# Four conditioning sums moved to the second layer's attention, and the first layer's attention with normalised probabilities and turned outputs

### What is the reference?

```python
mod = (jax.nn.silu(cond) @ P['ada_w'][l] + P['ada_b'][l])[:, None, :]   # ada_w[l]: 1024 x 6144
sh1, sc1, g1, sh2, sc2, g2 = jnp.split(mod, 6, axis=-1)
h = rms_norm(x, P['norm1_g'][l]) * (1 + sc1) + sh1
... # mixer: layer 1 is even_mixer, layer 2 is diff_mixer
x = x + g1 * out
h = rms_norm(x, P['norm2_g'][l]) * (1 + sc2) + sh2
x = x + g2 * hier_moe(h, P, l)
```

```python
p = jax.nn.softmax(sc, axis=-1).astype(v.dtype)
return jnp.einsum('bhmqk,bkhd->bqhmd', p, v)
...
out = jnp.concatenate([conv_out, o.reshape(b, s, MLA_HEADS * MLA_V)], axis=-1) @ P['ev_w_o'][e]
```

### What does the change do?

Sums 2 to 5 of layer 2's conditioning leave the steps of layer 1's attention and stand at steps 2, 7, 12 and 17 of layer 2's, with their columns three steps later; sum 1 stays. Their weights move in the stream with them, behind those of layer 2's projections.

In layer 1's attention the units go by pairs of heads. VectorE multiplies the exponentials of a unit (128 by 128 or 128 by 384, in place) by the reciprocal of the row sums before TensorE turns them. The product with the values has the values stationary, 64 columns for each of two heads side by side in the array, and the turned probabilities moving, so its output comes out turned, with two heads to a bank; ScalarE copies it (128 by 128) to where the output projection reads it. The division of the output on VectorE and the turning of the four chunks at the end are gone. `scale_router(0)` waits for the last output.

```diff
     return ((n - STATIC) // IN_GROUP, (n - STATIC) % IN_GROUP) if n >= STATIC else (None, None)
-def attention_units(l):
-
-    return [(h, t, m) for h in range(HEADS) for t in range(NT) for m in range((1, 2)[l])]
+def attention_units():
+
+    return [(2 * hp + half, t) for hp in range(HEADS // 2) for t in range(NT) for half in range(2)]
 MAPS = 2
...
     for s in range(PAIRS_OF_MAPS + OUT_LAG):
         def pair(behind):
             return s - behind if 0 <= s - behind < PAIRS_OF_MAPS else None
-        yield pair(0), pair(1), pair(TURN_LAG), pair(OUT_LAG)
+        yield pair(0), pair(1), pair(TURN_LAG), pair(OUT_LAG), DIFF_ADA_AT_STEP.get(s), DIFF_ADA_AT_STEP.get(s - ADA_LAG)
 IN_BLOCKS = [("glu_a", (0, 1)), ("glu_g", (0, 1)), ("glu_a", (2, 3)), ("glu_g", (2, 3)), ("rest", 0), ("rest", 1), ("rest", 2)]
 ADA_AFTER_BLOCK = {1: (0, 2), 2: (0, 3), 3: (0, 4), 4: (0, 5), 6: (1, 0)}
-ADA_AT_STEP = {2 + 5 * i: (1, 1 + i) for i in range(5)}
+ADA_AT_STEP = {2: (1, 1)}
+DIFF_ADA_AT_STEP = {2 + 5 * i: (1, 2 + i) for i in range(4)}
 ADA_LATE = ADA_AFTER_BLOCK[len(IN_BLOCKS) - 1]
 ADA_LAG = 3
...
-    n = len(attention_units(0))
+    n = len(attention_units())
     lag = 2
     for s in range(n + lag + 1):
         def units(behind):
             return [s - behind] if 0 <= s - behind < n else []
-        yield (units(0), units(lag), units(lag + 1), ADA_AT_STEP.get(s), ADA_AT_STEP.get(s - ADA_LAG),
+        yield (units(0), units(1), units(lag), [u // 2 for u in units(lag + 1) if u % 2], ADA_AT_STEP.get(s), ADA_AT_STEP.get(s - ADA_LAG),
                [what for what, at in CONV_AT_STEP.items() if at == s])
...
         else:
             for b in range(12):
                 out.append((("w_qkv", b), ("qkv", b, 2)))
+            for s in sorted(DIFF_ADA_AT_STEP):
+                ada(*DIFF_ADA_AT_STEP[s])
         for b in range(4):
             out.append((("w_o", l, b), ("out", l, 2 * b + 1)))
         out.append(("experts", l))
...
                 return slice(0, P) if t == 0 else slice(P, 4 * P)
             def attention():
-                units = attention_units(0)
+                units = attention_units()
                 is_read(pe, ("qT", 0, HEADS - 1))
                 is_read(pe, ("kT", 0, HEADS - 1))
-                for scores, turned, outs, sums, columns, conv in attention_steps():
+                for scores, normed, turned, outs, sums, columns, conv in attention_steps():
                     for u in scores:
-                        h, t, m = units[u]
+                        h, t = units[u]
                         out = opened(("S", 0, u))
                         keys = keys_of(t)
                         product(out[:, 0:keys.stop - keys.start], [(qT[0:QK, h, tile(t)], kT[0:QK, h, keys])], True)
                     for u in turned:
                         n = 1 if units[u][1] == 0 else 3
                         out = opened(("pT", 0, u))
-                        is_read(pe, ("S", 0, u))
+                        pe.wait_ge(sem("p_normed"), u + 1)
                         turn(out, [pbuf[:, u % 4, tile(j)] for j in range(n)])
-                    for u in outs:
-                        h, t, m = units[u]
+                    for pair in outs:
+                        t = units[2 * pair][1]
                         tiles = [0] if t == 0 else [1, 2, 3]
-                        out = opened(("o", 0, u))
-                        is_read(pe, ("pT", 0, u))
-                        product(out[:, 0:NOPE], [(pTbuf[:, u % 4, j, :], v_e[:, s, NOPE * h:NOPE * h + NOPE]) for j, s in enumerate(tiles)], True)
+                        out = opened(("o", 0, pair))
+                        is_read(pe, ("pT", 0, 2 * pair + 1))
+                        for j, s in enumerate(tiles):
+                            for half in range(2):
+                                h = units[2 * pair + half][0]
+                                mm = pe.matmul(out[NOPE * half:NOPE * half + NOPE, 0:P], v_e[:, s, NOPE * h:NOPE * h + NOPE],
+                                               pTbuf[:, (2 * pair + half) % 4, j, :], start=(j == 0), stop=(j == len(tiles) - 1),
+                                               tile_position=(0, NOPE * half))
+                        mm.then_inc(sem("filled"), 1)
                     if sums:
                         ada_sums(*sums)
                     if columns:
...
                         is_read(pe, ("pT", 1, out_of))
                         product(out[:, 0:DV], [(pTbuf[:, out_of % 4, j, :], v_o[:, s, DV * h:DV * h + DV])
                                                for j, s in enumerate([0] if t == 0 else [1, 2, 3])], True)
+                    if sums:
+                        ada_sums(*sums)
+                    if columns:
+                        ada_columns(*columns)
             def mixer_out(l):
...
                     c = order[k]
                     if l == 0 and c < NCH:
                         pe.wait_ge(sem("conv_out"), 2 * c + 2)
+                    elif l == 0:
+                        is_read(pe, ("o", 0, NT * (c - NCH) + NT - 1))
                     else:
-                        is_read(pe, ("oT", l, c - NCH if l == 0 else c))
-
-                if l == 0:
-                    is_read(pe, ("o", 0, NT * HEADS - 1))
-                    for j in range(NCH):
-                        turn(opened(("oT", l, j)), [o_e[:, t, P * j:P * j + P] for t in range(NT)])
-                else:
+                        is_read(pe, ("oT", l, c))
+
+                if l:
                     for j in range(KD):
                         pe.wait_ge(sem("o_normed"), j + 1)
                         turn(opened(("oT", l, j)), [o_o[:, t, P * j:P * j + P] for t in range(NT)])
...
                         n = 1 if units[u][1] == 0 else 3
                         is_filled(act, ("pT", 0, u))
                         if u >= 4:
-                            is_filled(act, ("o", 0, u - 4))
+                            is_filled(act, ("o", 0, (u - 4) // 2))
                         done(act.activation(pTbuf[:, u % 4, 0:n, :].rearrange("p a b -> p (a b)"), psum(("pT", 0, u))[:, 0:n * P], ACT.Copy))
+                    for pair in outs:
+                        hp, t = pair // NT, pair % NT
+                        is_filled(act, ("o", 0, pair))
+                        done(act.activation(hT[:, NCH + hp, tile(t)], psum(("o", 0, pair))[:, 0:P], ACT.Copy))
                     if sums:
                         ada_copy(*sums)
                     if "squares" in conv:
...
                     if "std" in conv:
                         is_filled(act, "conv_var")
                         done(act.activation(std[:, :], psum("conv_var")[:, 0:CONVO], ACT.Sqrt, scale=1.0 / CH, bias=eps[:, 0:1]))
-                for j in range((NCH, KD)[l]):
+                for j in range(KD) if l else ():
                     is_filled(act, ("oT", l, j))
-                    dst, src = hT[:, (NCH, 0)[l] + j, :], psum(("oT", l, j))[:, 0:TOK]
-                    done(act.activation(dst, src, ACT.Copy) if l == 0 else act.activation(dst, src, ACT.Identity, scale=col(C_SUB)))
+                    done(act.activation(hT[:, j, :], psum(("oT", l, j))[:, 0:TOK], ACT.Identity, scale=col(C_SUB)))
                 if l == 0:
                     for j in range(NCH):
                         act.wait_ge(sem("conv_normed"), j + 1)
...
             def scale_router(l):
+                if l == 0:
+                    is_filled(ve, ("o", 0, HEADS // 2 * NT - 1))
                 ve.memset(before[:, 0, :], 0.0)
                 ve.memset(scaled_router[:, :, :, NG + NE:], 0.0)
                 for j in range(2):
...
                 return ins
             def attention(taps):
-                units = attention_units(0)
-                for scores, turned, outs, sums, columns, conv in attention_steps():
+                units = attention_units()
+                for scores, normed, turned, outs, sums, columns, conv in attention_steps():
                     for u in scores:
                         n = P if units[u][1] == 0 else 3 * P
                         is_filled(ve, ("S", 0, u))
                         ve.tensor_reduce(out=negmax[:, u:u + 1], in_=psum(("S", 0, u))[:, 0:n], axis=AX.X, op=ALU.max,
                                          negate=True).then_inc(sem("negmax_ready"), 1)
                     next(taps, None)
-                    for u in outs:
-                        h, t, m = units[u]
+                    for u in normed:
+                        n = P if units[u][1] == 0 else 3 * P
                         is_read(ve, ("S", 0, u))
                         link(ve.reciprocal(rinv[:, u:u + 1], rowsum[:, u:u + 1]))
-                        is_filled(ve, ("o", 0, u))
-                        done(ve.tensor_scalar(o_e[:, t, NOPE * h:NOPE * h + NOPE], psum(("o", 0, u))[:, 0:NOPE], rinv[:, u:u + 1], None, ALU.mult))
```

(24 more changed lines are left out.)

### Where does the old version spend its time?

The page is one execution under the profiler, slowest core; times in us unless marked ns, Lnnn a source line. Parts: engine busy times, 40 slices in busy tenths (PEclk is TensorE's granted clock), DMA queues, the critical chain, the costliest instruction groups (busy, mean ns, idle before and its releaser), DMA issues.

```text
span 1119.4 us, 20330 instructions
## 1 busy us (share of the span) xinstructions
PE 958.4 (86%) x7602; PEld 639.0 (57%) x7602; DVE 486.2 (43%) x1245; ACT 333.5 (30%) x849; POOL 137.0 (12%) x193
## 2 busy tenths in 40 slices
PE   5899798999679988887869999887977898888877
PEld 3446655555465554545548888755546554555554
DVE  3069977531453433333340044397135443233325
ACT  3211344450423222222241111387023332222222
POOL 1400140000221100000000050500022100000000
PEclk8999899899879999999989999998987999999999
DMA  9999734692268999999973233300225999999994
GB/s 347 299 317 351 287 118 154 242 354 79 75 272 359 418 416 417 418 418 418 417 265 125 81 108 121 105 1 1 76 75 209 373 418 414 418 418 417 418 418 158
DMA packets 84910, 302.05 MB, mean 270 GB/s; under 512 B 5540, under 2 KB 34448, under 8 KB 68464
## 3 DMA queue, kind: packets, MB, share of 16 engines
q1 hardware_dynamic: 81584, 291.03, 66.8%
q0 software_dynamic: 2832, 8.61, 2.8%
q10 hardware_dynamic: 432, 1.57, 0.3%
HBM read 291.87 MB, written 9.32 MB: 269 GB/s over the span
## 4 chain that ended last, share of the span: by engine, by line
PE 48%; DMA 29%; DVE 16%; issue 3%; ACT 3%; POOL 1%; SPq 1%; DVEq 0%; ACTq 0%; POOLq 0%
DMA ring<-in_moe_w_up_dram 27%; PE banks L691 26%; PE banks L1022 5%; DVE a L1611 5%; PE banks L700 3%; PE banks L1066 3%; PE banks L729 2%; PE banks L1017 2%; DVE a L1546 2%; PE banks L1045 1%; DVE negmax L1697 1%; DVE rt L1546 1%; PE banks L1085 1%; DMA bc<-in_moe_be_dram 1%; PE banks L1050 1%
## 5 line engine op out<-in xcount | busy, mean ns | idle before, releaser
L691 PE MATMUL banks<-ring,h_and_rows 128*128 128x256 f32 (+1 forms) x720 | 155.2, 379 | 1.6 <-ACT h_and_rows L1241 1.6
L691 PEld LDWEIGHTS banks<-ring,h_and_rows 128*128 128x128 f32 x720 | 135.9, 193 | 21.4 <-DMA ring<-in_ev_w_in_dram 1.7
L1320 ACT ACTIVATE a<-banks 32x256 f32<-32x256 f32 (+1 forms) x208 | 88.3, 425 | 198.2 <-PE banks L1045 99.1
L1642 DVE SCALAR_TENSOR_TENSOR xT<-banks,mod,xT 128x128 f32<-128x128 f32 x352 | 118.6, 410 | 58.6 <-PE banks L1066 58.6
L1066 PE MATMUL banks<-a 128*128 128x384 f32 x352 | 129.2, 511 | 3.7 <-ACT a L1320 3.3
L691 PE MATMUL banks<-h_and_rows,ring 128*128 128x384 f32 x384 | 127.9, 493 | 1.6 <-ACT h_and_rows L1241 1.6
L1022 PE MATMUL banks<-ring,a 128*32 128x128 f32 x2560 | 91.0, 301 | 39.6 <-DMA ring<-in_moe_w_up_dram 37.6
L1546 DVE TENSOR_TENSOR a<-a,banks 64x128 f32<-64x128 f32 (+1 forms) x64 | 21.7, 340 | 236.4 <-ACT a L1303 236.4
L1022 PEld LDWEIGHTS banks<-ring,a 128*32 128x32 f32 x2560 | 80.0, 121 | 64.4 <-issue 61.3
L691 PEld LDWEIGHTS banks<-h_and_rows,ring 128*128 128x128 f32 x384 | 73.0, 192 | 53.7 <-issue 3.5
L1066 PEld LDWEIGHTS banks<-a 128*128 128x128 f32 x352 | 65.3, 196 | 46.0 <-ACT a L1320 4.6
(11 more groups left out here) (297 smaller groups left out, 1134.2 us busy)
## 6 DMA issues: line engine op xcount, KB each, us to landing
ring<-in_ada_w_dram SPq DMA_DIRECT2D x44, 1024.0 KB, 8.0
ring<-in_moe_w_gate_dram SPq DMA_DIRECT2D x44, 1024.0 KB, 16.5
ring<-in_moe_w_up_dram SPq DMA_DIRECT2D x44, 1024.0 KB, 18.6
ring<-in_moe_w_down_dram SPq DMA_DIRECT2D x44, 1024.0 KB, 17.9
h_and_rows<-in_moe_w_gate_dram SPq DMA_DIRECT2D x20, 1024.0 KB, 15.9
h_and_rows<-in_moe_w_up_dram SPq DMA_DIRECT2D x20, 1024.0 KB, 18.0
h_and_rows<-in_moe_w_down_dram SPq DMA_DIRECT2D x20, 1024.0 KB, 16.2
ring<-in_od_w_qkv_dram SPq DMA_DIRECT2D x12, 1024.0 KB, 5.5
```

The lines of the kernel that those rows point to most:

```text
L691: mm = pe.matmul(out, lhsT, rhs, start=(k == 0), stop=(k == len(pairs) - 1))
L1320: ins = act.activation(y_pair[q % BUFFERS][row:row + rows, width * b:width * b + width], work[3][rows * b:rows * b + rows, 0:width], ACT.Copy)
L1642: ins = ve.scalar_tensor_tensor(out=xT[:, c, a:b], in0=work_banks(l)[pair + k][:, a:b], scalar=mcol(l, 5, c, j), in1=xT[:, c, a:b], op0=AL ...
```

### How long did it take before?

| what | value |
|---|---|
| median of 3 runs | 1119.99 us (1116.03 to 1121.34) |
| the profiled execution's own time | 1121.07 us |
| its span in the profile | 1119.4 us |
| TensorE (PE) busy | 958.4 us, 86% of the span |
| VectorE (DVE) busy | 486.2 us, 43% |
| ScalarE (ACT) busy | 333.5 us, 30% |
| chain that ended last | PE 48%, DMA 29%, DVE 16% |
| L729, matmuls of the sums of conditioning | 352, 41.7 us busy |
| L1611, one tap of the convolution on VectorE | 629 ns mean of 120 |

### Did it help?

Run time went up by 0.68%.

The changed kernel took 1125.86 us in the median (1122.71 to 1131.22, 7 runs) against 1119.99 us: a ratio of 1.0068, with a 95% interval of 1.004 to 1.0096. It is slower by 0.7%, where the forecast was no change (1119 us, in a range of 1109 to 1129 us). The profiled execution took 1129.69 us, one of the three longest of the seven; its span is 1128.0 us.

The account below looks back on a forecast made before the run. Layer 1's attention was taken as bound by TensorE, layer 2's by VectorE and TensorE in turns; 14 us gained in layer 1 less 14 us lost in layer 2 gave 1119 us, in a range of 1109 to 1129 us.

Parts of the forecast that it names:

- predicted 14 us of loss: Layer 2's attention: each moved sum costs VectorE about 3.2 us without scores, columns 0.4 us; four times 3.6 us.
- predicted 14 us of gain: Layer 1's attention without four sums: 2 us, 4 us, 6 us and 2 us gained over its parts.
- the first term: Layer 1's attention up to step 8, steps with taps: 2 us gained, little because VectorE has about 2.2 us a step.
- the last two: Layer 1's attention behind the convolution: 6 us gained in the later steps and 2 us at the end.
- Gain and loss cancel: 14 less 14: Whole kernel: layer 1's 14 us gain equals layer 2's 14 us loss, with no transfer added.
- The term around the norm: Layer 1's attention, around the convolution's norm: 4 us gained.
- the way to slower: VectorE's multiplications fill layer 1's later steps, which gain nothing; each sum costs layer 2 4.3 us; about 1129 us.
- some 3 us on the product with two heads side by side: Layer 1's product with the values, two heads side by side: some 3 us of the whole stage go.
- 1.5 us on the turning at the end: End of layer 1's attention: the turning given up there gives back another 1.5 us.

Follow-up runs that it names:

- 2nd trace: The changed kernel run again unchanged, against the kernel before: 1121.68 us against 1116.49 us, ratio 1.0066.

### Why was the prediction wrong?

The forecast was no change: 14 us lost in layer 2's attention, 14 us gained in layer 1's. The main cause of the slower time is layer 2's attention: the four sums that moved there lengthen it by 13.4 us (59.1 to 72.5 us), and layer 1's attention gives back only 5.0 us in the first profiled execution and 9.3 us in a second. In the kernel with half of the moved sums' matmuls left out, whose layer 1 is the same, it gave back 10.3 us. In the first pair of traces the rest nearly cancels (1.5 us more ahead of layer 1's attention, 1.3 us less behind it), which makes 8.6 us in the spans; the medians say 5.9 us and the ratio of all runs 0.68%.

**Layer 2, predicted 14 us of loss: right, and for the reason given.** A sum holds TensorE for 3.57 us between the output of one step and the scores of the next, and VectorE, which was busy for 18.8 of 20 us, runs out of scores. Its idle time ahead of its maxima rose from 1.0 to 13.9 us. With half of each sum's matmuls left out, and all transfers kept, the stage fell by 7.0 us for 6.9 us taken out. Every microsecond of a sum there cost one, over the half that was tested.

**Layer 1, predicted 14 us of gain: wrong, in one term and in the clock.** The forecast added four terms, with TensorE at full clock: 2 us up to the end of the taps, 4 us around the convolution's norm, 6 us in the later steps and 2 us at the end. The parts of the stage, divided at the start of the product for the convolution's mean and at the end of the convolution's norm in the chains:

| part of layer 1's attention | before | after, 1st trace | after, 2nd trace | after, TensorE kept busy | rewritten, all five sums in it | sums moved, not rewritten |
|---|---|---|---|---|---|---|
| up to the mean | 21.5 us | 23.6 us | 21.7 us | 19.9 us | 25.3 us | 17.0 us |
| mean to norm | 20.7 us | 16.7 us | 16.7 us | 16.7 us | 16.9 us | 19.8 us |
| norm to output projection | 29.6 us | 26.4 us | 24.0 us | 21.8 us | 30.7 us | 23.9 us |
| all | 71.7 us | 66.8 us | 62.5 us | 58.4 us | 72.8 us | 60.7 us |
| of it at a granted clock of 0.50, about | 7 us | 20 us | 10 us | 0 us | 3 us | 10 us |

In the column "TensorE kept busy" the changed kernel makes 86 needless turns of the identity in TensorE's idle gaps, and its granted clock was 1.00. With the gaps so filled, the first term and the last two together come out nearly as forecast, 1.6 and 7.8 us. The step that failed is "Gain and loss cancel: 14 less 14", in its gain, for two reasons.

*The term around the norm.* Its 4 us are about one sum with its columns. But the sum that stood there ran beside the norm on VectorE and held nothing up. TensorE's timeline of the kernel before has the sum from 211.76 to 215.40 us:

```profile
211.76 3.64 PE L729 MATMUL banks<-ring,condS 128*32 128x512 f32 x32
```

Its chain goes through the norm instead, from 212.23 to 216.85 us:

```profile
212.23 2.57 DVE rstd L1676
...
214.82 2.03 DVE a L1546 x4
```

With the rewritten attention the part from mean to norm takes 16.9 us with that sum in it and 16.7 us without it, both at a granted clock of 1.00. First line and last line of the part in the two chains, with all five sums in the stage and with the gaps filled:

```profile
199.35 2.90 PE banks L697 x8
...
214.23 2.03 DVE a L1565 x4
```

```profile
193.00 2.90 PE banks L697 x8
...
207.71 2.03 DVE a L1573 x4
```

So the term is 0.2 us where the attention is rewritten, not 4. That the table shows 4.0 us is luck: the whole stretch of lower clock of the profile before lies in this part and makes about 3.4 us of it (an estimate: the missing share of the clock in 200 to 212 us times the length). At full clock on both sides the gain would be about 9.9 us, not 14: the 13.3 us by which the stage was shorter with the gaps filled, less 3.4.

*The clock.* The forecast took the gain at the clock that the rows of before showed. Four sums of 3.57 us had kept TensorE busy in this stage. Without them its idle time rose from 5.2 us of 69.9 to 14.7 us of 65.0 (first scores to output projection), and behind the two longest gaps (2.4 us ahead of the first turn of probabilities, 3.7 us during the convolution's norm on VectorE) its clock was granted at half for about 7 and 14 us. With the 86 needless turns in those gaps and five others, more work for TensorE, the granted clock was 1.00 throughout and the stage 8.3 us shorter than in the first trace, 4.1 us shorter than in the second.

**VectorE against the later steps.** That the multiplication of the probabilities (0.42 us) would fill the later steps was the way to slower that the prediction named, with 1129 us. It did not come about: with the gaps filled these steps gained 7.8 us.

**What the rewriting gave.** The prediction put some 3 us on the product with two heads side by side and 1.5 us on the turning at the end. No trace shows that the rewriting shortened layer 1's attention. With the sums moved and the attention left as it was, the stage took 60.7 us, of which about 10 us were at half clock; that is about 56 us at full clock (an estimate: 60.7 less half of 10), against 58.4 us measured for the rewritten attention. Up to the mean, both at full clock, the old attention took 17.0 us and the rewritten one 19.9 us. There VectorE's maximum, two taps, reciprocal and multiplication follow one another in the chain, about 2.1 us a step, which the prediction had seen coming. The old attention with its gaps filled was not run, and in the whole time the kernel with the sums moved alone was no faster, so this is not settled.

**What neither part does alone.** The forecast added the two parts up. With the rewritten attention alone the kernel took 1125.7 us against 1115.7 us. In its trace the shorter steps brought the fifth sum before its weights, and TensorE waited 4.8 us for them; but this was the fastest of its six executions, and the others, at a lower mean clock, have no trace. With the move alone it took 1127.5 us against 1115.7 us: 13.6 us lost in layer 2, 11.1 us gained in layer 1, which leaves most of the difference unexplained.

**What stays open.** Even with TensorE kept busy the kernel is 0.36 to 0.41% slower than before, 4 to 5 us, where 13.3 us gained and 13.0 us lost in the traces would give nothing. The profile of before, from which the gain is counted, is of an execution of 1121.07 us, above its median, with some 7 us at half clock in just this stage; if most executions lack that stretch, the 9.9 us of gain against 13.0 us of loss leave 3.1 us. Only one execution of the kernel before was profiled, so this is not shown.

The clock's part in the whole time is not settled either, but each execution's span and mean granted clock are on record and give a measure: the share of the clock that was not granted, times the span. Where the three kernels were timed side by side, the mean span was 1115.1 us before, 1122.7 us changed and 1118.7 us with TensorE kept busy, and this measure 58.7, 65.3 and 58.7 us. So of the 7.6 us by which the changed kernel is longer, 6.6 us are clock that was not granted; with the gaps filled that part is gone, and 3.5 us of other time remain. It is not the cost of the clock itself, as it counts the lower clock whether TensorE works or waits, and wherever in the kernel it falls: filling the gaps brought 4.0 us in the means, and 1.7 us in the medians. With the rewritten attention alone 8.8 of 9.3 us are clock by the same measure, with the move alone 7.7 of 11.1 us.

### What carries over to other kernels?

Work of TensorE that moved into another stage was paid at full price here. It stood as one block between two products for which VectorE waits, and although TensorE itself had idle time there (busy for 47.1 of 59.1 us), VectorE idled 13.9 us for four blocks of 3.57 us. So look for what waits on both sides of the new place. Work taken away from a stage need not give its duration: the sum that ran beside VectorE's norm, off the chain of waits, gave 0.2 us for 3.57 us of work, and the steps that then ran at half the clock took 4.1 to 8.3 us of the gain. For the clock, look for the stretches in which TensorE would now wait, and count some of the steps behind them at half the clock: in the first trace it was 0.50 for about 7 and 14 us behind gaps of 2.4 and 3.7 us. Their length alone does not tell. In the same trace the clock stayed at 1.00 behind gaps of 1.6 us (to 191.75 us) and 1.8 us (to 205.94 us), and in the kernel before it fell behind one of 1.5 us (to 202.35 us). Before a gain is counted from one profile, see whether that execution itself had a stretch at the lower clock in the stage.

### What did the runs show of the hardware that was not expected?

Turns of the identity, work without use, held TensorE's granted clock at 1.00 through a stage where it had fallen to 0.50 twice, and shortened the stage from 66.8 and 62.5 us to 58.4 us in both of its traces.

The product with 64 columns of values stationary, for two heads side by side, took 0.88 us for 12 records at full clock; two heads one after the other took 1.6 to 1.7 us (0.78 to 0.85 us for 6 records each).
